# Expert down pages issued from ScalarE's queue instead of SyncE's

**Profile.** One profiled execution on the slowest core, in us unless ns is written; L12 is line 12 of the kernel. 1 busy time (PEld: TensorE's weight loads), 2 busy tenths in 40 slices (PEclk: granted clock), 3 DMA queues, 4 the chain that ended last, 5 costly groups with the idle time before them and its releaser, 6 DMA issues.

```text
span 1559.9 us, 30469 instructions
## 1 busy us (share of the span) xinstructions
PE 1455.0 (93%) x14068; PEld 806.4 (52%) x14069; DVE 299.8 (19%) x652; ACT 160.8 (10%) x374; POOL 123.8 (8%) x206
## 2 busy tenths in 40 slices
PE   3999889999999998999999998999999878999995
PEld 0877447777778774454534443334444323443443
DVE  0246421000013475231110100101101000110132
ACT  1212231000002122210000000000000000000000
POOL 6022203000000220010000000000000000000100
PEclk7999999999999998999999999999999999999998
DMA  9647946444435476579999999999999999999991
GB/s 337 208 142 279 390 155 192 162 162 155 142 108 172 135 282 206 229 296 412 408 424 424 403 424 409 424 423 410 426 423 408 425 426 408 424 423 424 425 382 65
DMA packets 93279, 490.15 MB, mean 314 GB/s; under 512 B 7350, under 2 KB 53078, under 8 KB 62422
## 3 DMA queue, kind: packets, MB, share of 16 engines
q1 hardware_dynamic: 85788, 469.31, 75.8%
q0 software_dynamic: 7360, 18.85, 3.4%
HBM read 477.87 MB, written 10.26 MB: 313 GB/s over the span
## 4 chain that ended last, share of the span: by engine, by line
PE 73%; DMA 19%; DVE 5%; ACT 2%; issue 1%; POOL 0%; SPq 0%; DVEq 0%; POOLq 0%
PE ps L1351 24%; DMA arena<-in_moe_gate_up 13%; PE ps L1389 13%; PE ps L1202 9%; PE ps L864 7%; DMA arena<-in_moe_w_down 4%; PE ps L1210 4%; PE ps L1168 4%; PE ps L812 3%; DMA arena<-in_w_mod 1%; PE ps L846 1%; PE ps L1182 1%; PE ps L1190 1%; DVE o_scratch L1805 1%; PE ps L911 1%
## 5 line engine op out<-in xcount | busy, mean ns | idle before, releaser
L1351 PE MATMUL ps<-arena,scratch 128*32 128x448 f32 x5632 | 539.1, 542 | 32.1 <-DMA arena<-in_moe_gate_up 31.2
L1351 PEld LDWEIGHTS ps<-arena,scratch 128*32 128x32 f32 x5632 | 189.3, 110 | 374.9 <-issue 329.1
L1389 PE MATMUL ps<-arena,scratch 128*32 128x256 f32 x4928 | 272.0, 379 | 8.0 <-DMA arena<-in_moe_w_down 8.0
L1389 PEld LDWEIGHTS ps<-arena,scratch 128*32 128x32 f32 x4928 | 159.1, 110 | 120.0 <-DMA arena<-in_moe_w_down 11.8
L864 PE MATMUL ps<-arena,hT 128*128 128x256 f32 (+1 forms) x704 | 153.5, 376 | 0.0
L1202 PE MATMUL ps<-hT,arena 128*128 128x256 f32 x640 | 141.1, 379 | 0.0
L2127 DVE TENSOR_TENSOR scratch<-scratch,ps 128x448 f32<-128x448 f32 x44 | 27.3, 621 | 587.2 <-ACT scratch L1680 587.2
L864 PEld LDWEIGHTS ps<-arena,hT 128*128 128x128 f32 x704 | 130.6, 190 | 17.8 <-issue 1.1
L1202 PEld LDWEIGHTS ps<-hT,arena 128*128 128x128 f32 x640 | 121.6, 190 | 24.2 <-issue 8.6
L1680 ACT ACTIVATE scratch<-ps 128x448 f32<-128x448 f32 x44 | 24.0, 545 | 596.5 <-PE ps L1351 596.5
L1210 PE MATMUL ps<-arena,scratch 128*128 128x512 f32 x144 | 64.7, 592 | 0.0
(11 more groups left out here) (385 smaller groups left out, 834.3 us busy)
## 6 DMA issues: line engine op xcount, KB each, us to landing
arena<-in_moe_gate_up SPq DMA_DIRECT2D x128, 1792.0 KB, 30.3
arena<-in_moe_w_down SPq DMA_DIRECT2D x64, 1792.0 KB, 32.0
arena<-in_w_mod SPq DMA_DIRECT2D x48, 1024.0 KB, 6.9
arena<-in_w_in SPq DMA_DIRECT2D x20, 1024.0 KB, 6.9
arena<-in_ffn_w_gate SPq DMA_DIRECT2D x11, 1024.0 KB, 5.5
arena<-in_ffn_w_up SPq DMA_DIRECT2D x11, 1024.0 KB, 8.0
arena<-in_ffn_w_down SPq DMA_DIRECT2D x11, 1024.0 KB
arena<-in_w_out SPq DMA_DIRECT2D x8, 1024.0 KB, 8.1
```

The source lines that it names most:

```text
L1351: ins = mm(ps[32 * g:32 * g + 32, 2 * t + w, 0:GW], e_h[:, kt, 32 * t:32 * t + 32], moe_slot(key)[:, at:at + GW], start=(kt == 0), stop=(k ...
L1389: ins = mm(y_part(q, t), e_hidT[n % 2][:, t, 32 * r:32 * r + 32], moe_slot(("down", n, j))[:, QUARTER * i:QUARTER * i + QUARTER], start=(n ...
```

**Old kernel.**

| what | value |
|---|---|
| median of 3 runs | 1560.78 us |
| the profiled execution, its own time | 1561.83 us |
| its span in the profile | 1559.9 us |
| TensorE (PE) busy | 1455.0 us, 93% of the span |
| ScalarE (ACT) busy | 160.8 us, 10% |
| PE, gate/up of the experts (L1351) | 539.1 us busy |
| PE, down of the experts (L1389) | 272.0 us busy |
| gate/up pages (128), median from issue to landing | 30.3 us |
| down pages (64), median from issue to landing | 32.0 us |
| hardware queue's packets | 469.31 MB |

**Reference program.**

```python
def moe_swiglu(h, router, wg, wu, wd):
    logits = (h @ router).astype(jnp.float32)
    top_v, top_i = lax.top_k(logits, TOP_K)          # TOP_K = 2 of 8 experts
    w = jax.nn.softmax(top_v, axis=-1)
    gate = jnp.sum(jax.nn.one_hot(top_i, N_EXPERTS, dtype=jnp.float32) * w[..., None], axis=-2).astype(h.dtype)
    y = jnp.zeros_like(h)
    for e in range(N_EXPERTS):
        y = y + gate[..., e:e + 1] * ((jax.nn.silu(h @ wg[e]) * (h @ wu[e])) @ wd[e])
    return y
```

**Change tried.** The three helpers that find an expert's number, issue a page and wait for a buffer become functions of the engine. SyncE skips the down pages in its loop. ScalarE issues the four down pages of half n-1 at the head of its step for half n, ahead of that half's SiLU, each after the same wait for the page nine places before; those of the last half follow at once in the last step. Buffers, page order on TensorE and all waits for landed pages stay.

```diff
+        def find_expert(eng, expert_at, at):
+            if at == 1:
+                eng.wait_ge(slots_ready, 1)
+            rank = RANK_AT[at]
+            expert_at.append(eng.value_load(moe_ids[0:1, rank:rank + 1], min_val=0, max_val=E - 1))
+
+        def load_moe_page(eng, expert_at, m):
...
+            eng.dma_start(moe_slot(moe_pages[m]), src).then_inc(moe_loaded[m % MOE_SLOTS], 16)
+
+        def wait_moe_page_used(eng, m):
+            kind, n, j = moe_pages[m]
+            if moe_pages[m] in moe_used_at:
+                eng.wait_ge(moe_used, moe_used_at[moe_pages[m]])
+            elif kind == "down":
+                eng.wait_ge(down_done, DENSE_BLOCKS - 1 + n + 1)
+            else:
+                eng.wait_ge(gu_done, DENSE_BLOCKS + TILE_AT[n + 1])
...
             for m in range(MOE_SLOTS, len(moe_pages)):
-                wait_moe_page_used(m - MOE_SLOTS)
-                load_moe_page(m)
+                if moe_pages[m][0] == "down":
+                    continue
+                wait_moe_page_used(sp, m - MOE_SLOTS)
+                load_moe_page(sp, experts_sp, m)
...
                     act.sem_inc(y_copied_act, 1)
+                    experts_act = [0]
+
+                    def load_down(n):
+                        for j in range(DOWN_PAGES):
+                            m = moe_page_at[("down", n, j)]
+                            wait_moe_page_used(act, m - MOE_SLOTS)
+                            load_moe_page(act, experts_act, m)
+
                     for n in range(N_HALVES):
+                        if n:
+                            load_down(n - 1)
+                        if n == N_HALVES - 1:
+                            load_down(n)
                         for t in range(TILES_AT[n // 2]):
```

More of the change, by code:

```diff
@@ L462, in wait_moe_page @@
             eng.wait_ge(moe_loaded[m % MOE_SLOTS], 16 * (m // MOE_SLOTS + 1))
+        def find_expert(eng, expert_at, at):
[5 more added lines that the diff above has]
+            kind, n, j = moe_pages[m]
+            if n // 2 == len(expert_at):
+                find_expert(eng, expert_at, n // 2)
+            one, half = bass.ds(expert_at[n // 2], 1), n % 2
+            if kind == "down":
+                rows = io["moe_w_down"][0][one, HW * half:HW * half + HW, :].rearrange("e (p r) n -> p (e r n)", p=P)
+                src = rows[:, SW * j:SW * j + SW]
+            else:
+                src = io["moe_gate_up"][one, half, j].rearrange("e p w n -> p (e w n)")
+            eng.dma_start(moe_slot(moe_pages[m]), src).then_inc(moe_loaded[m % MOE_SLOTS], 16)
+        def wait_moe_page_used(eng, m):
+            kind, n, j = moe_pages[m]
+            if moe_pages[m] in moe_used_at:
+                eng.wait_ge(moe_used, moe_used_at[moe_pages[m]])
+            elif kind == "down":
+                eng.wait_ge(down_done, DENSE_BLOCKS - 1 + n + 1)
+            else:
+                eng.wait_ge(gu_done, DENSE_BLOCKS + TILE_AT[n + 1])
         SCATTER_BANKS = ((2, 3, 4, 5), (0, 1, 6, 7))
@@ L532, in expert_source @@
                 return io["moe_gate_up"][bass.ds(e, 1), half, :, :, int(kind == "up"), at:at + 256].rearrange("e k p n -> p (e k) n")
[L534 to L563, removed]
+            experts_sp = [0]
             def wait_ring_used(*slots):
@@ L570, in _ @@
             wait_ring_used(3, 4)
-            load_moe_page(0)
+            load_moe_page(sp, experts_sp, 0)
             sp.wait_ge(a_out, 4 * L)
-            load_moe_page(1)
+            load_moe_page(sp, experts_sp, 1)
             sp.wait_ge(mix_turned, NS * L)
@@ L576, in _ @@
             for m in (2, 3, 4):
-                load_moe_page(m)
+                load_moe_page(sp, experts_sp, m)
             wait_ring_used(5)
-            load_moe_page(5)
+            load_moe_page(sp, experts_sp, 5)
             wait_ring_used(0, 1)
-            load_moe_page(6)
+            load_moe_page(sp, experts_sp, 6)
             wait_ring_used(2)
-            load_moe_page(7)
+            load_moe_page(sp, experts_sp, 7)
             sp.wait_ge(gate_spread, 2 * L)
             sp.wait_ge(xs_added[1], 2 * (2 * L - 1))
-            load_moe_page(8)
+            load_moe_page(sp, experts_sp, 8)
             for m in range(MOE_SLOTS, len(moe_pages)):
-                wait_moe_page_used(m - MOE_SLOTS)
-                load_moe_page(m)
+                if moe_pages[m][0] == "down":
+                    continue
+                wait_moe_page_used(sp, m - MOE_SLOTS)
+                load_moe_page(sp, experts_sp, m)
             sp.wait_ge(gu_done, DENSE_BLOCKS + TILE_AT[N_HALVES])
```

**Forecast.** It took transfers to set the expert stage's pace, the end following half 13's eighth gate/up page. Overtaking down pages delay it 13 to 15 us, taken as 12, with nothing given back: 1573 us, range 1559 to 1584.

**Effect.** Slower: a run takes 0.73% more time than it did.

The changed kernel took 1574.11 us (median of five runs, 1569.28 to 1575.78) against 1560.78 us (now five runs, 1557.13 to 1566.17). It is slower by 13.3 us by the medians; the ratio is 1.0073, 95% interval 1.0048 to 1.0097, or 7.5 to 15.1 us, some 11 us. The profiled execution took 1570.54 us, its span is 1568.6 us.

What follows compares the result with a forecast made beforehand.

Steps and rivals of the forecast that it cites:

- the direction: Whole kernel: slower by over 0.5% given 0.65, within 0.5% 0.22, faster by over 0.5% 0.13.
- the mechanism: Expert stage: with two queues, half 12's down pages overtake half 13's last gate/up pages, needed first; at most 17.3 us.
- ScalarE as issuer costs nothing: Expert page issues: the change hardly moves an issue, as ScalarE reaches its waits before TensorE needs it; no size given.
- the shares would be about even: Two queues: engines alternate, so at about equal shares 3 to 3.5 pages are overtaken; shares may be less even.
- The 13 to 15 us: Page the chain waits for: its delay at about equal shares, 3 to 3.5 pages of 4.33 us each.
- the delays of the two stretches: Earlier short-expert stretch: its same delay does not add up, since the flow stays full between and bytes landed are fixed.
- The page named: End of the chain's transfers: eighth gate/up page of half 13, landing at 1382.9 us; moving this landing moves the end.
- The early down pages give nothing back: Behind 1382.9 us: TensorE hardly waits there, so down pages landing early gain nothing.
- The 12 us forecast: Whole kernel: the delay taken, below 13 to 15 us since shares may be less even.
- The strongest way to the other side: From 880 to 1383 us: fuller engines, 2% more flow, give 10 us, about 1552 us; faster by over 0.5%: 0.13.

**Why the prediction was right, and where it was off.**

The time (1574.11 us, 1573 forecast) and the direction were right, and so was the mechanism. (A page is one transfer of 1792 KB of weights; the gate/up pages of a half, which is half of an expert's hidden width, are needed ahead of the down pages of the half before.) The main cause is order, not speed: with the down pages in a second queue the DMA engines shared a full flow evenly between the two queues, down pages landed ahead of gate/up pages that TensorE needed first, and the last gate/up page of half 12 landed 15.75 us later (1341.11 - 681.73 = 659.38 us after the first expert matmul, before 1329.47 - 685.84 = 643.63). That is 3.6 pages, at 4.33 us for the 1792 KB of one. With only the four down pages of half 11 in the second queue, the kernel took 1573.26 us, the whole cost.

- That ScalarE as issuer costs nothing was right: with all pages behind the first nine issued by ScalarE through its one queue the kernel took 1561.47 us, as before.
- That the shares would be about even was right: pages waited for one after another came 8.6 us apart instead of 4.3. The 13 to 15 us that the prediction put on equal shares (3 to 3.5 pages) were a little short of the 15.75 us measured.
- That the delays of the two stretches around the experts with two tiles (halves 4 to 7 and 10 to 13) do not add up was right. With only the first eight halves' down pages in the second queue TensorE ended half 7's gate/up part 12.4 us late, but the last page waited for landed 696.67 us after the first expert matmul, before 697.08, and the kernel took 1562.34 us; with only the last eight halves' it took 1572.85 us. Between the two stretches the flow stayed full (from 1080 to 1190 us 419 GB/s, in that run as in the kernel before), so the bytes landed by a given time hardly changed, and only what landed ahead of the last page waited for counted.
- The page named was wrong. The prediction kept the last landing of the chain before, the eighth gate/up page of half 13, and let the down pages of half 12 overtake it. In the changed kernel the chain's last landing is the eighth page of half 12, overtaken by the down pages of half 11; half 13's pages are no longer waited for at all.
- "The early down pages give nothing back" was wrong. Behind half 12's last page TensorE needs 48.17 us to the end of half 13's gate/up part (1351.44 to 1399.61), before 53.46 (1337.19 to 1390.65): 5.29 us come back, 4.15 of them four waits that are gone (0.85, 0.73, 0.16 and 2.41 us), since TensorE now reached these pages later than they landed.
- A slower clock was not foreseen. The 80 matmuls behind the late page took 10.33 us instead of 7.72: 2.61 us more. Together 15.75 + 2.61 - 5.29 = 13.07 us, the growth of the expert stage in the profiled executions (852.04 to 865.11 us). The 12 us forecast, made by shading 13 to 15 us for less even shares, came near it by other terms: that 1573 lies so close to 1574.11 is partly luck.
- The strongest way to the other side, that two queues keep the engines fuller, did not show: from 1190 to 1390 us 413 GB/s flowed, before 418. With the pages put in turn into the two queues, which keeps nearly the order of need, the kernel took 1565.05 us, 3.6 us more than before, not less; there the last page waited for landed 3.55 us later at 417 GB/s, and why is not shown. The Trainium skill, "DMA: Bandwidth & Descriptors", section "Rules for kernel authors", states that spreading DMAs over issuing engines does not help bandwidth; the traces agree.

The busy time alone would mislead: the gate/up matmuls took 9.4 us longer in the profile (548.5 against 539.1) and the waits 5.9 us, which reads as if the clock were the main loss. Yet only the 2.61 us behind the late page of half 12 stand in the sum of the expert stage. The other slow matmuls stand ahead of that landing, and those in halves 4 to 7 cost nothing at the end: with only the first eight halves changed the kernel took 1562.34 us.

**What to carry to other kernels.**

When the transfers are full and the pages are needed in one fixed order, keep them in one queue in that order: a second queue takes half of the flow for pages that are needed later. Look for the last transfer that the chain waits for, and count the bytes that land ahead of it; delays ahead of an earlier landing are given back as long as the flow stays full. A shorter time from issue to landing is no gain by itself, since here it fell from 30.3 to 17.2 us while the kernel became slower: landed pages waited longer in the ring, so fewer were in flight.

**What the runs showed of the hardware that was not expected.**

TensorE's granted clock fell where the waits grew to over 5 us, and stayed lower into the matmuls that followed. In the changed kernel, around the late page of half 12 (columns as for the stretches above):

```profile
1330.00:1340.00 10.00, 2.49 (x28) 0.42 (x16) 0.00 (x0) 0.00 (x0) 0.00 (x0) 0.98 1.00 421
1340.00:1350.00 10.00, 8.89 (x68) 2.65 (x72) 2.46 (x4) 1.09 (x2) 0.00 (x0) 0.68 0.81 344
```

In the first of these stretches TensorE was busy 2.49 us; in the next the granted clock was 0.68 of full speed, a mean of its two levels, 1.2 and 2.4 GHz. The same number of matmuls, 16, took 3.22 us behind a wait of 5.38 us and 1.71 us behind one of 1.73 us. From 880 to 1070 us the mean clock was 1.00 before the change and 0.94 after it.

A long single wait was not needed, though. In the kernel before, after five waits of 0.99 to 2.60 us in a row, 48 matmuls took 6.26 us, and the granted clock from 1220 to 1230 us was 0.83:

```profile
1221.30 6.26 PE L1351 MATMUL ps<-arena,scratch 128*32 128x448 f32 x48 [2.60 <-DMA arena<-in_moe_gate_up]
```

After a like row of five waits (1.78, 1.16, 1.09, 1.08 and 2.60 us) 48 matmuls took 4.72 us at 1273.83 us. What decides between the two, these runs do not show.
